# The norm ahead of a fast feed-forward product: token sums read from PSUM, an earlier row scale, and low halves dealt out anew

### Which function is being tuned?

```python
def rmsnorm(x, g):
    xf = x.astype(F32)
    y = xf * lax.rsqrt(jnp.mean(xf * xf, axis=-1, keepdims=True) + EPS) * g.astype(F32)
    return y.astype(x.dtype)
...
        x = x + jnp.concatenate([tok.astype(dt), mo.astype(dt)], axis=-1) @ w_out[i]
        gu = rmsnorm(x, norm_ffn[i]) @ w_ffn_in[i]
        g, u = jnp.split(gu, 2, axis=-1)
        x = x + (jax.nn.silu(g) * u) @ w_ffn_out[i]
```

### What does the change do?

On VectorE the gain and the subtraction become one instruction that reads PSUM, and B22 is stored separately; T1's source is no longer kept:

```diff
-                def gains(p):
...
-                    tt(at_("T1", 1), at_("T1", 0), at_("T3", 0), ALU.subtract).then_inc(zV.sem, 1)
-                    tt(at_("T2", 1), at_("B22", 1), at_("T1", 1), ALU.subtract).then_inc(zV.sem, 1)
-                    tt(at_("T4", 1), at_("T2", 1), at_("T3", 1), ALU.subtract).then_inc(zV.sem, 1)
-                    tt(at_("T3", 1), at_("B22", 1), at_("T1", 0), ALU.subtract).then_inc(zV.sem, 1)
+                    def gained_less(out, z, b):
+                        for k in range(KH):
+                            ins = stt(out[:, k], src[z][:, k], col(gain + KH * z + k), b[:, k], ALU.mult, ALU.subtract)
+                        return ins
...
+                    gained_less(at_("T1", 1), 0, at_("T3", 0)).then_inc(zV.sem, 1)
+                    gained_less(at_("T2", 1), 1, at_("T1", 1)).then_inc(zV.sem, 1)
+                    between()
+                    tt(at_("B22", 1), src[1], col(gain + KH, KH).unsqueeze(2).to_broadcast([P, KH, n])).then_inc(zV.sem, 1)
+                    tt(at_("T4", 1), at_("T2", 1), at_("T3", 1), ALU.subtract).then_inc(zS if i == NPT else nG.sem, 1)
+                    gained_less(at_("T3", 1), 0, at_("B22", 1)).then_inc(nG.sem, 1)
```

On ScalarE the row scale of tile p goes ahead of the roundings of tile p - 2 (for the second half of the tokens), the roundings wait for their own sum, and the roundings of weight blocks 1 and 3 and the copy of product 0 go ahead of the last two tiles' roundings:

```diff
                 for p in range(NT + 2):
-                    if p >= 2:
+                    if p >= 2 and ORD[p - 2] < 4:
                         his(p - 2)
                     if p < NT:
                         wait(act, nV, r, "rstd")
                         A(xnf[0:m, r % 2, :], x[0:m, i, :], ACT.Copy, nX, r, "xn", scale=nrstd[0:m, r:r + 1])
+                    if p >= 2 and ORD[p - 2] >= 4:
+                        his(p - 2)
+                    if p == NT - 1:
+                        for q in (1, 3):
+                            w_hi_of(NCH * L, 0, q, NK * L + 1)
+                        wait(act, uP, NCH * L, "p0")
+                        A(P1S, ps[:, 4:6, 0:HC // 2], ACT.Copy, uA, NCH * L, "c1")
```

On GpSimd the low halves of the two weight blocks go ahead of the last tile; of the last tile GpSimd keeps T2 and T1, VectorE takes T3, B22, and, inside its first window, all of T4 (128 x 2112):

```diff
-                        for o in ("B22", "T2", "T3", "T1"):
+                        for o in ("T2", "T1", "B22", "T3") if p < NT - 1 else ("T2", "T1"):
...
+                    if p == NT - 2:
+                        end()
-                wait(pool, zA, L, "t4")
-                sub_(top["T4"][1], stage["T4", 1], top["T4"][0].bitcast(F32)).then_inc(zP.sem, 1)
```

```diff
+                wait(dve, nH, r0 + NT - 1, "hi")
+                for o in ("T3", "B22"):
+                    c = HS1 + P * 3
+                    tt(top[o][1][:, :, c:c + P], stage[o, 1][:, :, c:c + P], top[o][0][:, :, c:c + P].bitcast(F32),
+                       ALU.subtract).then_inc(zL.sem, 1)
+            def t4_lo(L):
+                wait(dve, zA, L, "t4")
+                tt(top["T4"][1], stage["T4", 1], top["T4"][0].bitcast(F32), ALU.subtract).then_inc(zL.sem, 1)
...
                     tt(U2, Y, P1S, ALU.add).then_inc(uV.sem, 1)
+                    if first:
+                        t4_lo(L)
```

On TensorE product 0 goes between the transposes of tiles 5 and 6, product 2 straight behind those of tile 7, and products 1, 3, 4, 5 wait for their own low half:

```diff
                 outs(*out, after=after, order=ORD)
-                for i in range(NT, NT + 2):
-                    after(i)
+                early(0)
+                after(NT)
+                after(NT + 1)
+                early(2)
...
                     if q == 1:
+                        pe.wait_ge(zT2, L + 1)
+                        wait(pe, nG, r0 + NT - 1, "g1")
+                    if q == 3:
+                        wait(pe, zL, L, "t3")
+                    if q == 4:
                         wait(pe, nP, r0 + NT - 1, "lo")
                     if q == 5:
-                        wait(pe, zP, L, "t4")
+                        wait(pe, zL, L, "t4")
```

More of the change, by code:

```diff
@@ L345, in hybrid_step @@
         down_loaded, spilled = sem("w_down_loaded"), sem("gated_stored")
-        zV, zA, zP = Steps(sem("up_sums_vec"), ["t1", "t2", "t4", "t3"]), Steps(sem("t4_act"), ["t4"]), Steps(sem("t4_pool"), ["t4"])
+        zV, zA = Steps(sem("up_sums_vec"), ["t1", "t2", "b22"]), Steps(sem("t4_act"), ["t4"])
+        zL, zT2 = Steps(sem("up_lo_vec"), ["t3", "b22", "t4"]), sem("t2_lo_pool")
+        zS = sem("t4_sample_vec")
         uP, uS = Steps(sem("up_pe"), [f"p{q}" for q in range(7)]), Steps(sem("sample_down_pe"), ["o"])
@@ L352, in hybrid_step @@
         x_block_in = {b: [sem(f"x_block_in{b[0]}{b[1]}_{k}") for k in range(NK)] for b in xblk}
-        y_keep_in = [sem(f"y_keep_in{k}") for k in range(NK)]
+        y_keep_in = [sem(f"y_keep_in_pair{k}") for k in range((NK + 1) // 2)]
         y_stream_in = [sem(f"y_stream_in{i}") for i in range(NSTR)]
@@ L447, in y_ready @@
                 if y_index(u, b) is ykeep:
-                    eng.wait_ge(y_keep_in[k], 16 * (2 * L + (2 if u >= 4 else 1)))
+                    both = 32 if k < NK - 1 else 16
+                    eng.wait_ge(y_keep_in[k // 2], both * (2 * L + (2 if u >= 4 else 1)))
                 else:
@@ L690, in y_keep_load @@
                 def y_keep_load(a, n, k):
-                    sp.dma_start(ykeep[k][:, :], y_rows(a, n, k)).then_inc(y_keep_in[k], 16)
+                    sp.dma_start(ykeep[k][:, :], y_rows(a, n, k)).then_inc(y_keep_in[k // 2], 16)
                 def y_stream_load(s, a, n, k):
@@ L973, in pair, with up_norm @@
                         prompt_hi(p, (s - 4) // 2)
-            def up_norm(L, r0, first):
+            def up_norm(L, r0, first, w_hi_of):
                 def norm_up_in(r, i, m):
@@ L985, in hi @@
                 def hi(o, c, n, z=1):
-                    nc.scalar.activation(top[o][0][:, :, c:c + n], stage[o, z][:, :, c:c + n], ACT.Copy)
+                    return nc.scalar.activation(top[o][0][:, :, c:c + n], stage[o, z][:, :, c:c + n], ACT.Copy)
                 def own_hi(o, z, c, n):
@@ L994, in his @@
                         c, n = (P * i, P) if i < 4 else (HS0, HS1)
-                        wait(act, nG, r, "g1")
+                        wait(act, nG, r, "g1" if i < 4 else "g0")
                         own_hi("B11", 0, c, n)
@@ L999, in his @@
                         c, n = (HS1 + P * (i - 4), P) if i < NPT else (0, HS1)
[L1000 to L1003, removed]
+                        wait(act, zV, pair_of(L, i), "t2")
+                        hi("T2", c, n)
+                        hi("T1", c, n)
+                        wait(act, zV, pair_of(L, i), "b22")
+                        hi("B22", c, n)
+                        wait(act, nG, r, "g1")
+                        ins = hi("T3", c, n)
                     ins.then_inc(nH.sem, 1)
@@ L1015, in up_norm @@
                         A(xnf[0:m, r % 2, :], x[0:m, i, :], ACT.Copy, nX, r, "xn", scale=nrstd[0:m, r:r + 1])
+                    if p >= 2 and ORD[p - 2] >= 4:
[4 more added lines that the diff above has]
+                        wait(act, uP, NCH * L, "p0")
+                        act.wait_ge(out_ready, OUTG * FOUT0[L])
+                        A(P1S, ps[:, 4:6, 0:HC // 2], ACT.Copy, uA, NCH * L, "c1")
                 wait(act, nT, r0 + NT - 1, "tr")
@@ L1050, in window @@
                         wait(act, uV, c - 1, "s4")
-                    A(P1S, ps[:, 4:6, 0:HC // 2], ACT.Copy, uA, c, "c1")
+                        A(P1S, ps[:, 4:6, 0:HC // 2], ACT.Copy, uA, c, "c1")
                     own(4, 0)
@@ L1074, in ffn @@
                     w_hi_of(N, 0, q, NK * L + 1)
-                up_norm(L, NORM_FFN[L], FOUT0[L] - 1)
-                for q in (1, 3):
-                    w_hi_of(N, 0, q, NK * L + 1)
+                up_norm(L, NORM_FFN[L], FOUT0[L] - 1, w_hi_of)
                 act.wait_ge(out_ready, OUTG * FOUT0[L])
@@ L1262, in sub_, with up_norm @@
                 return nc.gpsimd.tensor_tensor(out, a, b, ALU.subtract)
-            def up_norm(L, r0, middle):
+            def up_norm(L, r0, middle, end):
                 for p in range(NT):
@@ L1275, in up_norm @@
                         c, n = (HS1 + P * (i - 4), P) if i < NPT else (0, HS1)
-                        for o in ("B22", "T2", "T3", "T1"):
+                        for o in ("T2", "T1", "B22", "T3") if p < NT - 1 else ("T2", "T1"):
                             ins = sub_(top[o][1][:, :, c:c + n], stage[o, 1][:, :, c:c + n],
                                        top[o][0][:, :, c:c + n].bitcast(F32))
+                            if p == NT - 1 and o == "T2":
+                                ins.then_inc(zT2, 1)
                     ins.then_inc(nP.sem, 1)
@@ L1289, in w_sum @@
                     a, b, sign = {1: (wblk[4 * e + 2], wblk[4 * e + 3], 1), 2: (wsum[0], wblk[4 * e], -1),
-                                  3: (wblk[4 * e], wblk[4 * e + 2], -1), 4: (wblk[4 * e + 1], wsum[1], -1)}[k]
+                                  3: (wblk[4 * e + 2], wblk[4 * e], -1), 4: (wblk[4 * e + 1], wsum[1], -1)}[k]
                     if k == 2:
@@ L1334, in ffn, with first_los @@
                 w_lo_of(N, 0, 2, 1)
-                up_norm(L, NORM_FFN[L], first_sums)
-                w_lo_of(N, 0, 1, 2)
-                w_lo_of(N, 0, 3, 3)
+                def first_los():
+                    w_lo_of(N, 0, 1, 2)
```

(71 more changed lines are left out.)

### What does the profiler show before the change?

One profiled execution on the slowest core, in us unless ns is written; L12 is line 12 of the kernel. 1 busy time (PEld: TensorE's weight loads), 2 busy tenths in 40 slices (PEclk: granted clock), 3 DMA queues, 4 the chain that ended last, 5 costly groups with the idle time before them and its releaser, 6 DMA issues.

```text
span 2842.2 us, 43725 instructions
## 1 busy us (share of the span) xinstructions
PE 2577.8 (91%) x17008; PEld 2268.3 (80%) x17008; DVE 1362.9 (48%) x2020; ACT 961.6 (34%) x1782; POOL 1421.1 (50%) x982
## 2 busy tenths in 40 slices
PE   5889999999589999999996888888859999999998
PEld 5669999998489999987675767767559999998676
DVE  4343544445623223238883353565553222325887
ACT  4431122211532222223336342444542222223332
POOL 5003332233576666659985100110176666665996
PEclk9899999999799999999997899999879999999999
DMA  4221011110122332354430221101003333235342
GB/s 133 66 60 54 22 48 54 41 51 4 43 75 90 102 103 89 96 183 129 128 104 25 67 82 30 23 23 42 23 28 92 96 103 96 89 100 181 122 153 80
DMA packets 232877, 222.32 MB, mean 78 GB/s; under 512 B 24192, under 2 KB 180032, under 8 KB 232704
## 3 DMA queue, kind: packets, MB, share of 16 engines
q1 hardware_dynamic: 228576, 216.21, 24.5%
q10 hardware_dynamic: 4160, 4.19, 0.5%
HBM read 188.05 MB, written 34.34 MB: 78 GB/s over the span
## 4 chain that ended last, share of the span: by engine, by line
PE 72%; POOL 10%; DVE 6%; ACT 5%; issue 3%; PEld 2%; DMA 0%; SPq 0%; PEldq 0%; DVEq 0%; ACTq 0%; POOLq 0%
PE ps L2405 31%; PE ps L1964 14%; PE ps L2461 6%; PE ps L2002 6%; POOL w_ring_sum L1354 4%; POOL w_ring_l L1262 4%; PE ps L2288 3%; DVE up_T_1dt.float L1408 2%; PE ps L2416 2%; PE ps L2131 1%; PE ps L2142 1%; PE ps L2161 1%; POOL w_lo L768 1%; ACT normed_rows L792 1%; PEld ps L1991 1%
## 5 line engine op out<-in xcount | busy, mean ns | idle before, releaser
L768 POOL TENSOR_TENSOR w_lo<-w_raw,w_hi 128x1024 fp32r<-128x1024 f32 x62 | 146.5, 2370 | 800.9 <-ACT w_hi L764 800.9
L1262 POOL TENSOR_TENSOR w_ring_l<-w_sum,w_ring_h 128x512 fp32r<-128x512 f32 x176 | 245.8, 1397 | 177.8 <-ACT w_ring_h L1034 177.8
L2405 PE MATMUL ps<-up_T_0dt.float32r,w_ring_h 128*128 128x264 f32 x1408 | 288.0, 286 | 7.6 <-POOL w_ring_l L1262 6.0
L2405 PE MATMUL ps<-up_T_1dt.float32r,w_ring_h 128*128 128x264 f32 x1408 | 286.7, 285 | 0.0
L2405 PE MATMUL ps<-up_T_0dt.float32r,w_ring_l 128*128 128x264 f32 x1408 | 286.6, 285 | 0.0
L2461 PE MATMUL ps<-w_ring_h,x_ring_h 128*128 128x512 f32 x616 | 251.2, 408 | 26.6 <-POOL w_ring_l L1262 17.2
L1408 DVE TENSOR_TENSOR up_u<-ps,up_p 128x528 f32<-128x528 f32 x88 | 62.3, 708 | 444.2 <-PE ps L2405 444.2
L1262 POOL TENSOR_TENSOR w_ring_l<-w_block,w_ring_h 128x512 fp32r<-128x512 f32 x132 | 169.9, 1288 | 186.2 <-ACT w_ring_h L1034 186.2
L2461 PE MATMUL ps<-w_ring_l,x_ring_h 128*128 128x512 f32 x616 | 244.2, 396 | 0.0
L2461 PE MATMUL ps<-w_ring_h,x_ring_l 128*128 128x512 f32 x616 | 243.8, 396 | 0.0
L2405 PE MATMUL ps<-up_B_0dt.float32r,w_ring_h 128*128 128x264 f32 x1056 | 222.1, 292 | 20.8 <-ACT up_p L792 20.8
(11 more groups left out here) (290 smaller groups left out, 5766.7 us busy)
## 6 DMA issues: line engine op xcount, KB each, us to landing
w_block<-in_w_ffn_in_dram SPq DMA_DIRECT2D x176, 256.0 KB, 4.8
y_stream<-in_w_ffn_out_dram SPq DMA_DIRECT2D x110, 256.0 KB, 2.8
w_down_rows<-in_w_ffn_out_dram SPq DMA_DIRECT2D x44, 512.0 KB, 3.5
gated_rows<-gated SPq DMA_DIRECT2D x88, 256.0 KB, 2.3
x<-gated_rows SPq DMA_DIRECT2D x88, 256.0 KB, 6.4
w_raw<-in_w_in_hgrn_dram SPq DMA_DIRECT2D x52, 256.0 KB, 4.6
y_keep<-in_w_ffn_out_dram SPq DMA_DIRECT2D x44, 256.0 KB, 4.1
w_raw<-in_w_out_dram SPq DMA_DIRECT2D x32, 256.0 KB, 3.9
```

The costliest lines, as they stand in the source:

```text
L768: nc.gpsimd.tensor_tensor(slot(1, s), raw[:, z, :], slot(0, s).bitcast(F32), ALU.subtract).then_inc(w_lo, 1)
L1262: return nc.gpsimd.tensor_tensor(out, a, b, ALU.subtract)
L2405: ins = mmul(ps[:, b0 + g, 0:HC // 2], ring[a][r][:, P * k:P * k + P], xo[b][:, k, HC // 2 * g:HC // 2 * g + HC // 2], start=UP_START[q] a ...
```

### How fast was the old version?

| | |
|---|---|
| median of 3 runs | 2845.6 us (2843.03 to 2845.79) |
| profiled execution, its span | 2844.02 us, 2842.2 us |
| busy share: PE, DVE, ACT, POOL | 91%, 48%, 34%, 50% |
| layer 0: first square of this norm, start of product 1 | at 727.32, at 795.94 us |
| layer 0, 755 to 785 us: PE busy 8.5 of 30 us | granted clock 0.60, 0.50, 0.67 in each 10 us |
| layer 1: last sum ends, start of product 1 | at 2106.44, at 2119.69 us |
| layer 1, 2098 to 2110 us: PE busy 3.0 of 12 us | granted clock 0.78 |

### Faster or slower?

Run time went down by 1.1%.

The changed kernel takes 2815.5 us in the median of four runs (2812.3 to 2817.4), against 2845.69 us (2843.03 to 2848.99) for the kernel before: ratio 0.9893, 95% interval 0.9877 to 0.9908, or 30.2 us less. The profiled execution took 2812.3 us with a span of 2810.3 us (before: 2844.02 and 2842.2).

A forecast was written before the change was run, and what follows sets the result against it. No single engine was taken to bound the kernel: TensorE waits for the feed-forward's token operands. Saving 16 us in layer 0 and some 15 in layer 1, less 1 to 2 us, nets 30: 2815 us, between 2805 and 2828.

The forecast's parts named there:

- VectorE's last sum would end near 773 us instead of 782.69: Layer 0, second half of the tokens: faster tile steps on VectorE save 10 us over four tiles.
- The estimate of 0.25 us for a piece of 128 columns: Token sums on VectorE: each of twelve PSUM-reading pieces takes 0.25 us, estimated from 0.22 us for 64 columns.
- a tile was to need 5.4 us instead of 8: VectorE's step per tile: about 3.0 + 0.7 + 1.6 + 0.1 = 5.4 us, 2.5 us less than before.
- Then GpSimd decides: fifteen low halves at 1.4 us, product 1 at 779.5: Layer 0, GpSimd: weight sums end at 758.57, then fifteen low halves take 21 us, so product 1 starts at about 779.5.
- 16 us in layer 0, some 15 in layer 1: Feed-forward stretch ahead of product 1: saving claimed per layer, layer 1's stretch having the same form.
- A waiting TensorE gives back 1 to 2 us: TensorE's first product after waiting may run at the low clock, costing 1 to 2 us of the saving.
- behind it or to VectorE: Tail before product 1: 8.33 us of low halves shrink to one piece ahead; the rest goes behind product 1 or to VectorE.
- The copy and product 2 leave the tail as well: Tail between VectorE's last sum and product 1, 13.25 us before: the copy and product 2 no longer stand in it.
- The forecast gave GpSimd's low halves 1.23 to 1.7 us: GpSimd's queue ahead of product 1: time claimed for each of fifteen low halves, 1.4 us in the mean.
- The fear on the other side: PSUM banks held until a tile's last sum serialise its work, small pieces cost double: about 2855 us; slower given 0.03.

### Why was the prediction right?

The forecast was 2815 us; the measured median is 2815.5. The main cause of the gain is that product 1, the first feed-forward product that needs tokens of the second half, starts 15.7 to 16.9 us earlier in each of the two layers, and two parts of the change make most of it: the token sums that read PSUM, and what stands ahead of product 1 in GpSimd's queue of low halves. With the sums put back into SBUF the kernel took 2830.5 us, with the old order and owner of the low halves 2829.3 us: 15.0 and 13.8 us of the 30.2. Up to product 3, over both layers, they account for 13.5 and 12.9 of 30.45 us. The other 4 us are in no part that was undone alone; they may appear only when several are undone together, or belong to parts that no run undid, such as the reciprocal's place behind T2 or the roundings that wait for their own sum.

The mechanism was forecast as it came; that the number fits to half a microsecond is luck: the sum left out terms of 2 to 3 us, and the four runs spread over 5 us.

- *VectorE's last sum would end near 773 us instead of 782.69.* It ended at 771.78 in a run whose stage began 1.54 us earlier, so at 773.3 on the time scale of the trace before. The estimate of 0.25 us for a piece of 128 columns was close: four took 1.13 us. The sum behind it fits less well: a tile was to need 5.4 us instead of 8, and took 5.9 instead of 8.2 in the mean of four. The 5.4 left out the two adds to x (1.40 us together), which two of the four steps still hold; the one sum left with both operands in SBUF came cheaper, at 0.68 to 1.35 us instead of 1.6. And the 8 held waits, 2.8 us over the four steps and most of them for the root of the squares; the forecast gave no reason why they would go. In all 9.4 us were saved where 10 were forecast.
- *Then GpSimd decides: fifteen low halves at 1.4 us, product 1 at 779.5.* The fifteen took 20.8 us (756.68 to 777.49) where 21 were forecast, and product 1 started at 777.53, or 779.07 on the time scale before. GpSimd is the path, with no gap over 0.1 us, from 751.2 to 777.5.
- *16 us in layer 0, some 15 in layer 1.* 16.87 and 15.67 us up to product 1.
- *A waiting TensorE gives back 1 to 2 us.* 2.4 us in layer 0. TensorE had been idle for 10.1 us ahead of product 1, which then took 5.46 us at a granted clock of 0.53 (mostly the 1.2 GHz level; 0.60 with the 0.85 us behind it); before, 3.1 us after product 2 had ended, it took 3.15 us at 1.00 (2.4 GHz). The Trainium skill ("TensorE: Matmul & The Clock Gate", section "Part 1: The HAM clock gate") describes the array's clock as either half or full rate by recent activity; the two times, 5.46 and 3.15 us for the same product, agree. In layer 1 product 1 ran slowly in both kernels, 5.6 us before and 5.3 after, and nothing was given back; before, it came there 2.9 us after product 2 and yet at 0.50. Why the clock stayed low in that case was not looked into.

Two steps named more than was needed.

- *The low halves leave the path "behind it or to VectorE".* With all of them on GpSimd, but in the new order, the kernel took 2815.8 us, and product 4 waited 0.07 us: behind product 1 they cost nothing, and handing three of them to VectorE adds nothing to that. Whether the handing over alone, in the old order, would have done as much was not run.
- *"The copy and product 2 leave the tail as well."* They do, and it is worth nothing: with product 0 and its copy back behind the transposes, and product 2 behind them, the kernel took 2816.0 us. Product 2 fits into TensorE's idle time while GpSimd works; product 1, right behind it, then starts 2.4 us later but takes 3.10 us instead of 5.46, and product 3 starts at the same time to within 0.01 us in layer 0.

The forecast gave GpSimd's low halves 1.23 to 1.7 us, but did not say that the SBUF sums themselves slow GpSimd down. With the sums put back into SBUF, GpSimd's stretch from the first weight sum to the low half of T2 of tile 7 grew by 6.5 us: 3.9 us were its own instructions, 1.71 instead of 1.23 us each, and 2.6 us were waits for late sums. Product 1 hung on the late sums for the most part: of the 7.0 us by which it came later in layer 0, 5.6 were there when GpSimd started tile 6, and the slower instructions behind that added 1.3.

The fear on the other side, that PSUM banks held until a tile's last sum would put normalising, turning and summing in a row, did not come true: the transposes waited for the banks (5.10 us ahead of those of tile 7), but VectorE was busy for 22.84 of 23.58 us. The earlier row scale was not what saved it; without it the kernel took 2817.7 us, with product 3 at most 0.28 us later.

### What carries over to other kernels?

When VectorE and GpSimd work side by side, count a VectorE instruction with two SBUF operands twice: it took 1.66 us instead of 0.69 beside GpSimd, and GpSimd's instruction beside it took 1.71 instead of 1.23. Where one operand could be read from PSUM, even in four small pieces with the gain folded in, the sum took 1.13 us and GpSimd's instruction beside it stayed at 1.23. On an engine whose queue is the path, first look at what stands ahead of the instruction that is waited for: here a new order alone, with nothing handed over, gave the whole gain of the queue. And where TensorE waited for GpSimd anyway, moving a product forward into the wait bought nothing: the next product then ran at the low clock, 5.46 us instead of 3.10.

### What did the runs show of the hardware that was not expected?

With all low halves on GpSimd in the new order, VectorE's first product of gate and up rows (two SBUF operands, 128 x 528), which took 1.50 us in both layers of the changed kernel, took 4.78 us in layer 0 and 4.79 in layer 1. With all of them on GpSimd in the old order it took 1.76 and 1.77 us, so it is not their number that does it. VectorE's timeline of the run with the new order, layer 0:

```profile
799.86 4.78 DVE L1432 TENSOR_TENSOR gated<-up_gate,up_u 128x528 f32<-128x528 f32 x1
```

GpSimd's timeline of the same run and stretch:

```profile
799.03 1.28 POOL L1316 TENSOR_TENSOR w_sum<-w_block,w_sum 128x512 f32<-128x512 f32 x1
...
802.78 1.29 POOL L1274 TENSOR_TENSOR w_ring_l<-w_block,w_ring_h 128x512 fp32r<-128x512 f32 x1
```

GpSimd ran these and two between them without a gap, at 1.28 to 1.29 us each, until 804.07, and VectorE ended 0.57 us later. By these rows it did not get through beside one GpSimd instruction but only behind four in a row, while elsewhere both were slowed (1.66 and 1.71 us). What decides between the two was not tried.
